# Gates of 36 tokens in each of 16 plain expert tiles, four more paired tiles, and the first norm moved into the time-mixing block

## The diff under test

The turns go into 16 plain tiles instead of 24, three in each: one between the halves and two behind the tile. So 40 tiles are plain, and 44 pairs are taken by seven products. The block of the first norm is gone: its load, squares, sum and scaling stand at the head of the time mixing's block, chunk by chunk with the splitting of the normalised chunks, with the squares added on VectorE ahead of one pair of matmuls, and the first two projections interleaved by chunk with a lag of 4. The split weights have one place in SBUF over three stages, so that the time mixing's block loads and splits the first tile of the retention, and the retention's block that of the merge (and each loads the next one or two).

```diff
 # gates_stage
-    MIDDLE = EARLY + 2 * NST
+    MIDDLE = EARLY + 4 * NST // 3
     PLAIN = MIDDLE + 4
     PAIRED = (ROWS - PLAIN) // 2
...
-            with eng.Fori(0, NST) as s:
-                for k in range(2):
-                    middle(s, 2 * k)
-                    tile(EARLY + 2 * s + k + late, (k + late) % 2, True)
-                    middle(s, 2 * k + 1)
+            with eng.Fori(0, NST // 3) as q:
+                for k in range(4):
+                    turn(middle, q, 3 * k)
+                    tile(EARLY + 4 * q + k + late, (k + late) % 2, True)
+                    turn(middle, q, 3 * k + 1)
+                    turn(middle, q, 3 * k + 2)
+
+        def turn(middle, q, n):
+            middle(3 * q + n // 4, n % 4)
...
-            with pe.Fori(0, NST) as s:
-                for k in range(2):
-                    tile(EARLY + 2 * s + k + 1, (k + 1) % 2, True, lambda: middle(s, 2 * k))
-                    middle(s, 2 * k + 1)
+            with pe.Fori(0, NST // 3) as q:
+                for k in range(4):
+                    tile(EARLY + 4 * q + k + 1, (k + 1) % 2, True, lambda: turn(middle, q, 3 * k))
+                    turn(middle, q, 3 * k + 1)
+                    turn(middle, q, 3 * k + 2)
 # norm_stage
+    if load is not None:
+        K.first_norm = load, gain
+        return
 # rwkv_stage, ScalarE
+            for c in range(DC):
+                if c % 4 == 0:
+                    act.wait_ge(x_in[c // 4], 16)
+                act.activation(K.hn[:, c, :], xin[:, c, :], ACT.Square).then_inc(squared, 1)
+            act.wait_ge(meant, 1)
+            act.activation(rstd1[:, :], rstd1[:, :], ACT.Ln)
+            act.drain()
+            act.activation(rstd1[:, :], rstd1[:, :], ACT.Exp, scale=-0.5).then_inc(rooted, 1)
             high(0)
             for c in range(DC):
+                act.wait_ge(normed, c + 1)
                 act.copy(K.hn_high[:, c, :], K.hn[:, c, :]).then_inc(hn_h, 1)
-            high(1)
+                if c == 3:
+                    high(1)
 # rwkv_stage, TensorE
-            project_pieces(0, 6 * DC)
+            pe.wait_ge(added, DC)
+            for h in range(2):
+                last = pe.matmul(Z[0][:, h, :], K.ones[:, :], ssq[:, h * HT:(h + 1) * HT], start=True, stop=True)
+            last.then_inc(summed, 1)
+            pe.wait_ge(meant, 1)
+            LAG = 4
+            project_pieces([n * DC + c - LAG * n for c in range(DC + LAG) for n in range(2) if 0 <= c - LAG * n < DC])
+            project_pieces(2 * DC, 6 * DC)
 # rwkv_stage, VectorE
+            dve.memset(ssq[:, :], 0.0)
+            dve.drain()
+            for c in range(DC):
+                dve.wait_ge(squared, c + 1)
+                dve.tensor_tensor(ssq[:, :], ssq[:, :], K.hn[:, c, :], ALU.add).then_inc(added, 1)
+                dve.drain()
+            dve.wait_ge(summed, 1)
+            dve.tensor_scalar(halves(rstd1[:, :]), Z[0], 1.0 / D, EPS, ALU.mult, ALU.add).then_inc(meant, 1)
+            dve.wait_ge(rooted, 1)
...
+            for c in range(3):
+                norm(c)
             lows(0)
             for c in range(DC):
                 dve.wait_ge(hn_h, c + 1)
                 low(dve, K.low[:, c, :], K.hn[:, c, :], K.hn_high[:, c, :]).then_inc(hn_l, 1)
-            lows(1)
+                if c + 3 < DC:
+                    norm(c + 3)
+                if c == 3:
+                    lows(1)
 # ret_stage: the first tile's weights are there; the block ends with the merge's next ones loaded
+        ahead = tiles + [("G", K.gates_made), ("G", K.gates_made + 1)]
+        SPLIT = len(tiles) + 1
...
-                    if c == 0:
-                        pe.wait_ge(split_l, n + 1)
+                    if c == 0 and n:
+                        pe.wait_ge(split_l, n)
...
-            part(0)
             part(1)
 # out_stage (merge): no lead load and no lead split
-            for q in range(4):
-                sp.dma_start(raw[:, 0, 4 * q:4 * q + 4, :], lead[:, 4 * q:4 * q + 4, :]).then_inc(quarter_in[q], 16)
-            load(1)
...
-                    if u == 0 and c % 4 == 0:
-                        pe.wait_ge(lead_l, c // 4 + 1)
```

More of the change, by code:

```diff
@@ L151, in norm_stage @@
         return
+    if load is not None:
+        K.first_norm = load, gain
+        return
     with ExitStack() as ctx:
-        ld = [ctx.enter_context(nc.semaphore(tag + f"_loaded{q}")) for q in range(4)] if load is not None else []
         sq = ctx.enter_context(nc.semaphore(tag + "_squared"))
@@ L165, in _ @@
         def _(sp):
-            if load is not None:
-                for q in range(4):
-                    sp.dma_start(src[:, 4 * q:4 * q + 4, :], load[:, 4 * q:4 * q + 4, :]).then_inc(ld[q], 16)
             if store is not None:
@@ L177, in _ @@
             for c in range(DC):
-                if load is not None and c % 4 == 0:
-                    act.wait_ge(ld[c // 4], 16)
                 act.activation(dst[:, c, :], src[:, c, :], ACT.Square).then_inc(sq, 1)
@@ L236, in rwkv_stage @@
         K.hn_high_at = nc.sbuf_base - 4 * DC * T
+        xin, (x_from, gain) = overlaid(nc, "rwkv_x", [P, DC, T], F32), K.first_norm
         raw = sb("w", [P, DC, P])
-        wh, wl = (ctx.enter_context(nc.sbuf_tensor("rwkv_" + n, [P, 2, DC, P], F32R)) for n in ("wh", "wl"))
         low2 = sb("low2", [P, 2 * P])
@@ L256, in rwkv_stage @@
         lo0, lo1, lo2 = sb("lo0", [P, T]), sb("lo1", [P, T]), sb("lo2", [32, T])
-        kk, ksq, cs, cse = sb("kk", [P, T]), sb("ksq", [P, T]), sb("cs", [P, T]), sb("cse", [P, T])
+        kk, ksq, cs = sb("kk", [P, T]), sb("ksq", [P, T]), sb("cs", [P, T])
+        K.weights_at = K.hn_high_at + 2 * 4 * DC * T + 4 * 2 * DC
+        sb("gap", [P, (K.weights_at + 8 * DC * P - nc.sbuf_base) // 4])
+        wh, wl = (ctx.enter_context(nc.sbuf_tensor("rwkv_" + n, [P, 2, DC, P], F32R)) for n in ("wh", "wl"))
+        K.tile_high, K.tile_low = wh, wl
+        cse = sb("cse", [P, T])
         sg, at, winc, gg = sb("sg", [P, T]), sb("at", [P, T]), sb("winc", [P, T]), sb("gg", [P, T])
@@ L272, in rwkv_stage @@
         oo = sb("oo", [P, T])
+        ssq, rstd1 = oo, gbuf
         ROWS2 = [slice(HEAD * h, HEAD * h + HEAD) for h in range(2)]
@@ L311, in rwkv_stage @@
         tiles, number, per = stream.tiles, stream.number, 3
+        ahead = tiles + [("next", 0)]
         K.gates_made = stream.gates
@@ L327, in rwkv_stage @@
         hn_h, hn_l = sem("hn_high"), sem("hn_low")
+        x_in = [sem(f"x_in{q}") for q in range(4)]
+        squared, added, summed = sem("squared"), sem("squares_added"), sem("squares_summed")
+        meant, rooted, normed = sem("mean"), sem("rstd"), sem("normed")
         small, state_in = sem("small_weights"), sem("state_in")
@@ L381, in load @@
             def load(n):
-                if n < len(tiles):
-                    x, j = tiles[n]
+                if n < len(ahead):
+                    x, j = ahead[n]
                     if n:
@@ L389, in load @@
                     else:
-                        if x == "g":
+                        if x == "next":
+                            src = a["w_ret"][0, 0]
+                        elif x == "g":
                             src = a["w_ga"][j] if j < DC else a["w_gb"][j - DC]
@@ L394, in load @@
                         sp.dma_start(raw[:, :, :], src).then_inc(w_in, 16)
+            for q in range(4):
+                sp.dma_start(xin[:, 4 * q:4 * q + 4, :], x_from[:, 4 * q:4 * q + 4, :]).then_inc(x_in[q], 16)
             load(0)
@@ L588, in _, with project_pieces @@
             pe_s.ahead(pe)
-            def project_pieces(lo, hi):
-                for q in range(lo, hi):
+            def project_pieces(*span):
+                for q in range(*span) if len(span) == 2 else span[0]:
                     n, c = q // DC, q % DC
@@ L771, in lows, with norm @@
                         last.then_inc(split_l[n % 2], 1)
+            dve.memset(ssq[:, :], 0.0)
[7 more added lines that the diff above has]
+            dve.wait_ge(rooted, 1)
+            def norm(c):
+                dve.scalar_tensor_tensor(out=K.hn[:, c, :], in0=xin[:, c, :], scalar=gain[:, c:c + 1],
+                                         in1=rstd1[:, :], op0=ALU.mult, op1=ALU.mult).then_inc(normed, 1)
+            for c in range(3):
+                norm(c)
             lows(0)
@@ L967, in ret_stage @@
         NT = NRC + 1
-        raw = sb("w", [P, 2, DC, P])
-        wh, wl = sb("wh", [P, 2, DC, P], F32R), sb("wl", [P, 2, DC, P], F32R)
         vf = sb("vf", [P, 2, T])
@@ L975, in ret_stage @@
         vt = sb("vt", [P, NRC + 1, VH])
+        kd = sb("kd", [P, NRC, P])
+        sb("gap", [P, (K.weights_at - nc.sbuf_base) // 4])
+        sb("weights", [P, 3, 2, DC, P])
+        raw = nc.alloc_sbuf_tensor_at("ret_w", [P, 2, DC, P], F32, offset=K.weights_at)
+        wh, wl = K.tile_high, K.tile_low
+        K.tile_raw = raw
         sm = sb("sm", [P, NRC + 1, RC])
-        kd = sb("kd", [P, NRC, P])
```

(40 more changed lines are left out.)

## The computation

```python
hn = rmsnorm(x, norm1)
z_a, q_b, k_b, v_b, g_b, g_merge = jnp.split(hn @ w_in, IN_SPLITS, axis=-1)
o_a, shift_new, wkv_new = rwkv7_branch(z_a, shift0, wkv0, ...)
o_b, ret_new = retention_branch(q_b, k_b, v_b, g_b, ret0, pos)
gate_a, gate_b = jnp.split(jax.nn.sigmoid(g_merge), 2, axis=-1)
x = x + (gate_a * (o_a @ w_pa) + gate_b * (o_b @ w_pb)) @ w_out
x = x + peer(rmsnorm(x, norm2).reshape(bsz * t, d), ...).reshape(bsz, t, d)
# peer: e, gate = the chosen experts and their softmax weights
h = gelu(einsum('bhkd,bd->bhk', peer_u[e], xb))
return einsum('bhk,bhkd->bd', gate * h, peer_v[e])
```

## The kernel as it stood

| what | value |
|---|---|
| time, median of 3 runs | 6254.51 us (6254.19 to 6261.04) |
| time of the profiled execution | 6255.48 us |
| its span | 6253.7 us |
| TensorE matmul busy | 6055.4 us (97%) |
| VectorE busy | 3282.1 us (52%) |
| ScalarE busy | 1746.7 us (28%) |
| GpSimd busy | 370.3 us (6%) |
| first projection matmul of the time mixing | at 55.30 us |
| first retention matmul | at 932.2 us |
| first merge matmul | at 1787.5 us |
| turns of the gates on TensorE, first to last | 3155.7 to 3583.1 us |
| products of pairs on TensorE, first to last | 3628.2 to 4522.4 us |

### Its profile

How to read it: one execution, slowest core, us unless ns; L and a number is a source line. 1 busy time by engine, 2 the same in 40 slices (tenths; PEclk the granted TensorE clock), 3 DMA queues, 4 the chain that set the end, 5 groups by cost and what they waited for, 6 DMA issues and landing times. The chain is left out here.

```text
span 6253.7 us, 107388 instructions
## 1 busy us (share of the span) xinstructions
PE 6055.4 (97%) x45375; PEld 5577.0 (89%) x45375; DVE 3282.1 (52%) x4862; ACT 1746.7 (28%) x2178; POOL 370.3 (6%) x247
## 2 busy tenths in 40 slices
PE   7999989999999999899999999999999999999998
PEld 7877879999999999899999999999978888888886
DVE  3565652232321233357866777777655555555555
ACT  3333322222222222222244433333322222222221
POOL 1000000000000000000056700000000000000000
PEclk9999999999999999999999999999999999999999
DMA  2111112222232433222333433333354444444443
GB/s 96 36 47 44 40 73 96 88 103 82 100 113 104 143 118 136 97 84 73 107 143 149 171 130 121 121 122 121 101 166 126 125 125 125 126 126 125 126 126 98
DMA packets 367844, 680.68 MB, mean 109 GB/s; under 512 B 222496, under 2 KB 229664, under 8 KB 337056
## 3 DMA queue, kind: packets, MB, share of 16 engines
q1 hardware_dynamic: 360464, 656.85, 32.4%
q10 hardware_dynamic: 7056, 19.00, 0.8%
HBM read 562.40 MB, written 113.37 MB: 108 GB/s over the span
## 5 line engine op out<-in xcount | busy, mean ns | idle before, releaser
L2338 PE MATMUL ps<-va_vh,va_h_parts 128*128 128x512 f32 x2560 | 1008.4, 394 | 19.1 <-DVE va_h_parts L140 14.2
L2342 PE MATMUL ps<-va_vl,va_h_parts 128*128 128x512 f32 x2560 | 1016.1, 397 | 0.0
L2470 DVE TENSOR_TENSOR va_y<-va_y,ps 128x512 f32<-128x512 f32 x640 | 440.3, 688 | 755.5 <-PE ps L2342 755.3
L2340 PE MATMUL ps<-va_vh,va_h_parts 128*128 128x512 f32 x2048 | 814.9, 398 | 0.0
L2338 PEld LDWEIGHTS ps<-va_vh,va_h_parts 128*128 128x128 f32 x2560 | 484.4, 189 | 133.0 <-DVE va_vl L140 19.8
L2342 PEld LDWEIGHTS ps<-va_vl,va_h_parts 128*128 128x128 f32 x2560 | 482.5, 188 | 114.2
L140 DVE TENSOR_TENSOR ah_ul<-ah_u,ah_uh 128x1024 fp32r<-128x1024 f32 (+1 forms) x288 | 428.8, 1489 | 267.9 <-ACT ah_uh L1967 213.0
L1093 PE MATMUL ps<-rwkv_hn_high,ret_wh 128*128 128x288 f32 x1664 | 494.1, 312 | 16.0 <-DVE ret_wl L140 16.0
L1094 PE MATMUL ps<-hn_low,ret_wh 128*128 128x288 f32 x1664 | 472.0, 298 | 0.0
L2340 PEld LDWEIGHTS ps<-va_vh,va_h_parts 128*128 128x128 f32 x2048 | 384.2, 188 | 94.8
L1800 PE MATMUL ps<-hn_high,ah_uh 128*128 128x288 f32 x1536 | 433.0, 298 | 3.3 <-DVE ah_ul L140 3.2
(11 more groups left out here) (420 smaller groups left out, 13679.2 us busy)
## 6 DMA issues: line engine op xcount, KB each, us to landing
va_v<-peer_v SPq DMA_DIRECT2D x256, 512.0 KB, 3.7
ah_u<-peer_u SPq DMA_DIRECT2D x160, 512.0 KB, 4.9
ret_w<-w_ret SPq DMA_DIRECT2D x48, 1024.0 KB, 4.9
ah_u<-peer_u SPq DMA_DIRECT2D x48, 1024.0 KB, 5.1
h_kept<-ah_h SPq DMA_DIRECT2D x128, 288.0 KB, 2.1
gates<-ah_stage SPq DMA_DIRECT2D x12, 3072.0 KB, 9.7
va_h<-h_kept SPq DMA_DIRECT2D x128, 288.0 KB, 3.2
va_g<-gates SPq DMA_DIRECT2D x128, 288.0 KB, 3.9
```

What stands on the lines that cost most here:

```text
L2338: pe.matmul(Z[bank], mine, high, start=(j == 0), stop=False)
L2340: pe.matmul(Z[bank], hx[:, k // 2, j, 2 * T - TP + P * m:2 * T - TP + P * m + P], high, start=False, stop=False)
L2342: return pe.matmul(Z[bank], mine, lows, start=False, stop=(j == R - 1))
L2470: dve.tensor_tensor(part, part, Z[bank], ALU.add).then_inc(added, 1)
```

## On the chip

Slower: a run takes 0.99% more time than it did.

| what | before | after |
|---|---|---|
| time, median of 3 runs | 6254.51 us | 6321.06 us (6317.22 to 6322.56) |
| ratio to before, 95% interval | | 1.0099 (1.0082 to 1.0116) |
| span of the profiled execution | 6253.7 us | 6315.4 us |
| last matmul of the time mixing's projections starts | 914.3 | 900.4 |
| first retention matmul | 932.2 | 909.3 |

The kernel became 1% slower. In the two profiled executions it is 30 us ahead up to the first turn of the gates, and at the last turn still 29.5; the pairs then take 91 us more. So the stretch of the turns, which lost 8 of its 24 tiles, did not get shorter at all: 428.1 us where it had taken 427.4.

What follows compares the result with a forecast made beforehand. The prediction took TensorE, busy 97% of the span, to bound the kernel. Its terms, -19 - 9 - 5 - 10 + 45 + 5 = +7, gave 6262 us, range 6240 to 6284.

Steps and rivals of the forecast that it cites:

- the wait of adjacent turns: Gates, turns two and three of a tile: about 8.5 us for both, not 5.7; 2.8 us over 16 tiles, plus 45.
- 43 us of gains: Whole kernel: minus 19 at the start, minus 9 and minus 5 at the retention and merge starts, minus 10 for pairs.
- GpSimd's groups: Gates: the next turn's tiles, prepared only as the last turn frees them, at 1.6 us a group; plus 45 us.
- ScalarE's late copies: Gates, where a block is stored between adjacent turns: ScalarE's copies come late, plus 5 us or so.
- the cost of the turns: Gates: plus 45 us for adjacent turns and plus 5 or so for late copies, 50 us together.
- The starts: Start of kernel, retention and merge: minus 19, about minus 9 and minus 5, 33 us of gain together.
- the forecast 9 and 5: First retention and first merge tile: with ready weights only the previous stage's drain remains, about minus 9 and minus 5 us.
- The first two projections: Time mixing's block: starting near 33 us, the first two tiles end near 63 instead of 82, minus 19 us.
- the stall for the second tile's weights: Time mixing's first two tiles: a stall of some 4 us while the second tile's weights load.
- VectorE's pace of 1.4 us a chunk: Time mixing's block: normalising and splitting alternate on VectorE at 1.4 us per chunk, feeding the first two tiles.
- The pairs: Expert tiles: eight plain tiles leave (98 us), four pairs of 168 matmuls come (4 x 21.4 to 22.4), minus 10 us.

## Review

### Why the prediction was wrong

**The main cause.** The change made the kernel 66.6 us slower because the second and third turn of the gates stand next to each other on TensorE. (A turn is 24 one-hot matmuls for 12 tokens, in three groups of 8.) A turn's three groups are prepared by VectorE and GpSimd only after the turn before has used the buffers. With projection matmuls between two turns this is hidden; without them TensorE waits for each group. With the two turns of a tile put next to each other in the kernel before, and nothing else changed, it took 6421.7 instead of 6257.0 us. With the changed kernel's three turns spread over the tile (and the weights' load moved ahead of a store) it took 6253.8 instead of 6303.5 us with that load moved alone. That load is a second cause: issued behind a store in the middle of a tile, it stopped TensorE four times for 8 us, and moving it took 29 us off the stretch of the turns. With the gates laid out as before and all the rest of the change kept, the kernel took 6232.1 us, so the whole loss lies in the layout of the gates and their tiles.

**What the prediction had.** It named the wait of adjacent turns, put a price of 50 us on it and its neighbours (45 for GpSimd's groups, 5 for ScalarE's late copies), set 43 us of gains against it, and came to a loss of 7 us: 6262 us, range 6240 to 6284. The time was 6321 us. The wait was there as described; the step that failed is the cost of the turns, forecast at 50 us, which was about 100. Of its terms, ScalarE's copies were mis-sized, 37.8 us instead of 5, and the work that ran slower behind the waits, about 27 us, was put at nothing.

How the 100 come about: the stretch from the first turn to the last took 427.8 us before, 3.1 of them waits. Its 48 turns of 2.84 us leave 288.4 for 23.5 tiles, 12.3 us each (the first turn stands in the middle of a tile). Now 15.5 tiles and 48 turns would be 326.5 us; the stretch took 428.5. Of the 102 us between, 75.3 are waits, where 3.1 were before.

- **Waiting for GpSimd's groups: forecast 45, measured 37.5 us, of which 3.1 were there before.** The forecast took 2.8 us for each of 16 pairs of adjacent turns. Twelve pairs waited, 2.9 us on average; in the other four the longer wait for ScalarE came instead, which the forecast did not have, so its sum is near in part by luck. The whole pair was off: forecast 8.5 us for both turns, and 9.6 where the trace shows one, because a group left GpSimd every 1.98 us and not every 1.6. The 1.6 was a mean of three unlike groups, 1.86, 2.02 and 1.04 us, the last of them prepared when VectorE had stopped. Between two adjacent turns VectorE goes on at once with the next compares, and the third group takes 2.02 us too. One such group in the kernel before, alone, and one in the changed kernel, beside VectorE:

```profile
3256.39 1.04 POOL L2017 TENSOR_TENSOR ah_rows<-ah_hot,slots 128x512 f32<-128x512 f32 x1
...
3250.69 2.02 POOL L2059 TENSOR_TENSOR ah_rows<-ah_hot,slots 128x512 f32<-128x512 f32 x1
```

The Trainium skill (SBUF — State Buffer, section Who interferes with whom) states that a VectorE instruction with two SBUF inputs contends with a GpSimd instruction that reads SBUF, and by that rule VectorE's compares would slow GpSimd's groups; the trace agrees, with 1.04 against 2.02 us.

- **Waiting for ScalarE's copies: forecast 5, measured 37.8 us.** Four of the nine waits are of about 8 us. I had seen that ScalarE waits for the store of a full block; I had not followed SyncE's order. Three turns a tile move the store of every third block to the middle of a tile, ahead of the load of the weights that ScalarE splits next. The load then ended 12 us after its issue, and ScalarE needed it after 5 us. In the kernel before, loads behind a store took 11.3 us or more as well, but ScalarE came to them only about 12 us after their issue, and TensorE did not wait. With that load issued ahead of the store the waits for ScalarE fell to 15.9 us, the stretch from 428.5 to 399.4 us, and the time to 6303.5 us.
- **Slower work: not forecast, about 27 us.** Of the 102 us, 75.3 are waits. The rest is work that ran slower: the granted clock was 0.93 over the stretch and 1.00 before. Counted over the times when TensorE was busy, the missing clock makes about 20 us; the rest goes with turns in three pieces of 1.16 us instead of one of 2.84. After an 8 us wait the clock was 0.50, the lower of its two levels (1.2 against 2.4 GHz), and a turn took 4.28 instead of 2.84 us. In the run with two turns next to each other in the kernel before, three gaps of 0.8 to 1.7 us were followed by a lower clock: the same 8 matmuls took 1.16, 1.87 and 2.08 us. There the waits cost 94 us and slower work some 76 more, about 64 of them by the clock. Such gaps did not always do it: in the changed kernel the matmuls slowed down in 6 of the 12 turns that waited for GpSimd, and in the other 6, with gaps of 1.67, 0.82 and 0.82 us, they did not. What parts the two is not shown. The Trainium skill (TensorE: Matmul & The Clock Gate, section HAM oscillation — how this bites in real kernels) describes a similar pattern, a loop in which TensorE waits for a transfer in every pass and starts each pass on its slow clock. There it is one long wait in each pass; the run with two turns next to each other slowed down in each of its 24 pairs by gaps of 2.2 us at most, and here the measurement decides.

**The starts: forecast 33 us of gain, 30 in the trace, and 25 in the time of a run with the new start and the old gates (6232.1 against 6257.0 us).** The trace of the changed kernel is a favourable one: its first turn starts at 3125.5 us, and at 3132.1 to 3134.6 in the three other kernels with the same start. Retention and merge begin 7.0 us after the last work of the stage before, instead of 16.0 and 11.5, which are the forecast 9 and 5. The first two projections, forecast to end at 63 instead of 82 us, ended at 69.5 instead of 82.6: 13 us and not 19. The forecast had the stall for the second tile's weights (some 4 us, measured 4.5), and let VectorE's pace of 1.4 us a chunk set the end. But VectorE had finished the last chunk at 58.8, and from the end of the stall at 44.95 TensorE did not wait any more: its own matmuls set the end, at first with the clock at 0.50.

```profile
42.00:46.00 4.00, 1.05 (x4) 1.06 (x5) 4.00 (x4) 1.97 (x4) 0.00 (x0) 0.66 0.06 10
46.00:50.00 4.00, 4.00 (x19) 4.00 (x18) 4.00 (x7) 1.82 (x4) 0.00 (x0) 0.50 0.43 55
50.00:54.00 4.00, 4.00 (x32) 4.00 (x32) 4.00 (x7) 1.87 (x3) 0.00 (x0) 0.98 0.02 4
```

(Windows of the changed kernel: us, busy us of PE, PEld, DVE, ACT, POOL with instructions, granted clock, DMA share, GB/s. In the second window 19 matmuls fill the time in which 32 run in the third.)

**The pairs: forecast 10 us of gain, about 7 measured.** Eight plain tiles of 12.3 us left, 98 us; the pairs' stretch grew by 90.9 us for four pairs, 22.7 each, where 21.4 to 22.4 had been forecast. A pair saves 24 of 192 matmuls but has some time of its own: its 168 matmuls would take 21.5 us at the pace of the plain tiles.

**The sum.** 30 us ahead at the first turn; 98 us of tiles gone from the turns' stretch and 99 us of waits and slower work put in; 91 us of pairs: 62 us, beside 61.7 us between the spans. With the weights' load moved ahead of the store the time is 18 us under the changed kernel although the stretch is 29 us shorter; the first turn of that execution starts 7.7 us later, with the same work ahead of it, and the cause of such differences stays open. With spread turns and the load moved, 27.8 us of waits are left.

### What to carry over

When work is moved closer together on the bounding engine, ask for every item what the other engines must do between it and its neighbour, and whether the buffers let them start earlier; a sum of busy time does not show it (here GpSimd was busy for only 272 of 428 us). Follow the queue of the issuing engine through the new order as well: a large store ahead of a load can cost nothing while the load is needed 12 us later, and stop three engines when it is needed after 5. And add to the waits of TensorE the slower work behind them: here it was about a third of the waits in the changed kernel (27 beside 75 us), and four fifths with two turns next to each other in the kernel before (76 beside 94 us).

### What was not expected of the hardware

- Gaps of about 2 us and less, one after another, can cost TensorE its clock: with two turns next to each other in the kernel before, and 1.67, 0.82 and 1.18 us of waiting ahead of groups of 8 matmuls, the granted clock went from 1.00 to 0.52. With 1.67, 0.82 and 0.82 us in the changed kernel it stayed at 1.00 in some turns and fell in others.
- The cost of a wait is then more than the wait: 94 us of waits came with some 76 us of slower work.
- GpSimd's group of 128x512 took 1.04 us alone, 1.8 to 2.1 beside VectorE's compares, and about 3.1 beside its subtraction of 128x2048.
